# Eight-core decoder trunk: each panel's down projection moved behind the next panel's output projection

### What does this kernel compute?

```python
def reference(x, ...):                      # x (8, 2048, 1024), 2 layers
    for l in range(2):
        h = rmsnorm(x, g_mix[l])
        a_val, a_gate, b_u, b_v, c_q, c_k, c_v = split(h @ w_in[l])
        y_a = conformer_conv(a_val, a_gate, ...)          # causal depthwise conv, width 31, layernorm, silu
        y_b = chunked_sgu(b_u, b_v, ...)                  # gelu, layernorm, 128x128 position mixing, gate
        y_c = stick_breaking_attention(c_q, c_k, c_v)     # 8 heads of 64, strictly causal
        y = concat([_rms(y_a), _rms(y_b), _rms(y_c)]) * g_out[l]
        x = x + y @ w_out[l]
        h = rmsnorm(x, g_ffn[l])
        up = causal_dwconv(h @ w_up[l], ffn_conv_w[l], ffn_conv_b[l])     # width 3
        gate, val = split(up)                             # 2816 channels each
        x = x + (silu(gate) * val) @ w_down[l]
    return rmsnorm(x, g_final)
```

### What does the change do?

In the plan, the down projection of panel q-1 no longer follows its up projection; it comes after the output projection of panel q and its norm, ahead of the up projection of panel q. The gating unit and convolution of panel q+1, which ran inside the up projection, are spread over that down projection (panel 1's stay in the first up projection). The norm for the next input projection, which ran inside the down projection, runs in the last steps of the up projection. Attention beats are dealt out by a table of shares. A panel's final scalings are eight plan steps and not one, and part of the final norms moves into the down projection of panel 6. The reloaded residual tiles use other slots of gv, and each cast has a semaphore of its own.

```diff
--- before.py
+++ after.py
@@ -40,6 +40,8 @@
 DENSE = (5, 6, 7)
 NU, NL, NP, NA, NSQ = 4, 3, 2, 2, 3
 NG = 4
+SHARE = (dict(out=0.2, down=0.0, up=0.6, inp=0.2), dict(out=0.14, down=0.26, up=0.4, inp=0.2),
+         dict(out=0.14, down=0.3, up=0.5, inp=0.06), dict(out=0.14, down=0.3, up=0.56, inp=0.0))
 NTAP = 62
 WIN_COLS = ((256, 384, 0, 128), (512, 640, 768, 896), (1536, 1664, 1792, 1920), (2048, 2176, 2304, 2432),
             (1024, 1152, 1280, 1408))
@@ -185,7 +187,10 @@
     r = p.rs(0, s, 1.0 / D, ("h", h0 + 8) if which != "fin" else ("fin", 8 * (p.n_fin + 1)))
     yield
     if which == "fin":
-        p.add("finmul", q=q, r=r, source=source)
+        for m in range(8):
+            p.add("finmul", q=q, r=r, m=m, source=source)
+            if m < 7:
+                yield
         p.n_fin += 1
         p.add("fst", q=q, n=p.n_fin, source=source)
     else:
@@ -420,7 +425,15 @@
     casts = iter([(0, i) for i in range(5, 26)] + [(1, i) for i in range(26)])
     att = [att_beats(p, q) for q in range(NQ)]
     left = [16 * (q % 4 + 1) + 1 for q in range(NQ)]
-    ahead = [round(0.16 * n) if q else 0 for q, n in enumerate(left)]
+    total = list(left)
+
+    def share(q, stage):
+
+        if q >= NQ or q == 0:
+            return 5 if q == 0 and stage == "inp" else 0
+        part = SHARE[0 if q == 1 else 3 if q == NQ - 1 else 2 if q == 3 else 1][stage]
+        return round(total[q] * part)
+
     n_beat = [0]
 
     def cast_next(after=None):
@@ -450,49 +463,49 @@
             next(conv)
         if k % 4 == 3:
             cast_next(3 if k < 4 else 4 if k < 8 else 5 + k // 4 - 2)
+    extra = chain(sgu_steps(p, 0), conv, conv_tail_steps(p, 0))
+    nxt = norm_in_steps(p, 1, src)
+    n_extra = 20
+    for k in range(n_extra):
+        next(extra, None)
+        if k >= 8:
+            next(nxt, None)
+        beats(0, due(total[0] - share(0, "inp"), k, n_extra))
+    run(extra)
+    run(nxt)
     for q in range(NQ):
         more = q + 1 < NQ
-        extra = chain(sgu_steps(p, q), conv, conv_tail_steps(p, q))
-        n_extra = 20
-        total = left[q]
-        if more:
-            share_a = round(total * (0.2 if q != 3 else 0))
-            share_d = round(total * (0.42 if q != 3 else 0.5))
-        else:
-            share_a, share_d = 0, round(total * 0.42)
-        if q == 0:
-            nxt = norm_in_steps(p, 1, src)
-            share_a = 5
-            for k in range(n_extra):
-                next(extra, None)
-                if k >= 8:
-                    next(nxt, None)
-                beats(0, due(total - share_a, k, n_extra))
-            run(extra)
-            run(nxt)
-        else:
-            share_u = total - share_a - share_d
+        yc = yc_steps(p, q)
+        if q:
+            n_up = share(q, "up")
             ups = ffn_up_steps(p, q - 1)
             for k in range(44):
                 next(ups)
-                for _ in range(due(n_extra, k, 44)):
-                    next(extra, None)
-                if q == 1 and k % 4 == 0:
-                    cast_next()
+                if q == 1:
+                    for _ in range(due(n_extra, k, 44)):
+                        next(extra, None)
+                    if k % 4 == 0:
+                        cast_next()
                 if k == 4 and more:
                     src = load_panel(p, q + 1, "in")
-                beats(q, due(share_u, k, 44))
+                    nxt = norm_in_steps(p, q + 1, src)
+                if more and 37 <= k < 42:
+                    next(nxt)
+                    if k > 37:
+                        next(nxt)
+                if more:
+                    beats(q, due(n_up, k, 44))
+                elif k < 38:
+                    beats(q, due(n_up, k, 38))
+                else:
+                    beats(q, left[q])
+                    next(yc, None)
             run(ups)
-            run(extra)
-            nxt = norm_in_steps(p, q + 1, src) if more else iter(())
-            beats(q, 1)
-            for k, _ in enumerate(ffn_down_steps(p, q - 1)):
-                for _ in range(2):
-                    next(nxt, None)
-                beats(q, due(share_d - 1, k, 8))
-            run(nxt)
+            if q == 1:
+                run(extra)
+            if more:
+                run(nxt)
         src = load_panel(p, q, "re")
-        yc = yc_steps(p, q)
         conv = iter(())
         if more:
             conv = conv_steps(p, q + 1, 31)
@@ -500,7 +513,7 @@
                 if k >= 7:
                     next(conv)
                 if 8 <= k < 15:
-                    beats(q, due(share_a, k - 8, 7))
+                    beats(q, due(share(q, "inp"), k - 8, 7))
                 if k == 7 and q == 3 or k == 14:
                     beats(q, left[q])
                 if k > 15:
@@ -520,19 +533,33 @@
             next(conv, None)
             if k:
                 next(nf)
-                beats(q + 1, due(ahead[q + 1] if more else 0, k, 9))
+                beats(q + 1, due(share(q + 1, "out"), k, 9))
         next(nf)
         next(conv, None)
         next(nf)
         if more:
-            beats(q + 1, due(ahead[q + 1], 8, 9))
+            beats(q + 1, due(share(q + 1, "out"), 8, 9))
         run(nf)
         if more:
             p.add("xst", q=q, slots=p.wout[q])
             p.n_xst += 1
-    fin = fin_steps(p)
+            extra = chain(sgu_steps(p, q + 1), conv, conv_tail_steps(p, q + 1))
+        if not more:
+            fin = fin_steps(p)
+        if q:
+            n_down = share(q + 1, "down")
+            for k, _ in enumerate(ffn_down_steps(p, q - 1)):
+                if more:
+                    for _ in range(due(n_extra, k, 8)):
+                        next(extra, None)
+                    beats(q + 1, due(n_down, k, 8))
+                else:
+                    for _ in range(due(17, k, 8)):
+                        next(fin)
+            if more:
+                run(extra)
     for k, _ in enumerate(ffn_up_steps(p, NQ - 1)):
-        if k % 15 >= 4:
+        if k >= 3:
             next(fin, None)
     for _ in ffn_down_steps(p, NQ - 1):
         next(fin, None)
@@ -643,7 +670,7 @@
 
     def xl(q, n):
 
-        return gv[(22 * q + 18 + n % 2) % NG][:, 0, :]
+        return gv[(22 * q + 20 + n % 2) % NG][:, 0, :]
 
     def wview(n):
         job = jobs[n]
@@ -662,7 +689,7 @@
         w_landed = [sem("w_landed%d" % i) for i in range(3)]
         first_landed = [sem("first_landed%d" % i) for i in range(5)]
         kept = [sem("kept%d" % i) for i in range(5)]
-        cast_done = [sem("cast_done%d" % i) for i in range(26)]
+        cast_done = [sem("cast_done%d" % i) for i in range(52)]
         const_landed = [sem("const_landed%d" % i) for i in range(3)]
         pvec_landed = [sem("pvec_landed%d" % i) for i in range(2)]
         par_landed = [sem("par_landed%d" % i) for i in range(2)]
@@ -1046,8 +1073,8 @@
                     act.wait_ge(mul_done, n - NG + 1)
                 if g == 0 and which == 0:
                     act.wait_ge(hfix_done, q + 1)
-                if q and g < 2 and which == 0:
-                    act.wait_ge(xl_stored[g], 16 * (f["xl"] // 2))
+                if q and 2 <= g < 4 and which == 0:
+                    act.wait_ge(xl_stored[g - 2], 16 * (f["xl"] // 2))
                 act.wait_ge(bank_full[s.bank], s.full)
                 act.activation(out=halo[:, which, g, :], in_=bank(s.bank)[:, 510:512],
                                func=AF.Copy).then_inc(t0_done, 1)
@@ -1115,10 +1142,9 @@
                 dve.wait_ge(rs_ready, f["r"])
                 kind, what = f["source"]
                 buf = xf[what % 2] if kind == "spare" else xp
-                for m in range(8):
-                    dve.scalar_tensor_tensor(out=buf[:, m, :], in0=buf[:, m, :], scalar=pv(f["q"], PV_GL + m),
-                                             in1=rs[0][:, :], op0=ALU.mult,
-                                             op1=ALU.mult).then_inc(fin_done, 1)
+                m = f["m"]
+                dve.scalar_tensor_tensor(out=buf[:, m, :], in0=buf[:, m, :], scalar=pv(f["q"], PV_GL + m),
+                                         in1=rs[0][:, :], op0=ALU.mult, op1=ALU.mult).then_inc(fin_done, 1)
 
             rolled = [0]
 
@@ -1316,7 +1342,7 @@
         def _(pool):
             def cast(l, i):
                 src, dst, n = weights(ALL_TILES[i][0], l, ALL_TILES[i][1])
-                pool.dma_start(out=dst, in_=src).then_inc(cast_done[n], 16)
+                pool.dma_start(out=dst, in_=src).then_inc(cast_done[26 * l + n], 16)
 
             def setup(f):
                 if f["l"] == 0:
@@ -1375,7 +1401,7 @@
                     if job.kind == "in" and job.l == 0:
                         sp.wait_ge(kept[i], 16)
                     else:
-                        sp.wait_ge(cast_done[i], 16 * (job.l if job.kind == "in" else job.l + 1))
+                        sp.wait_ge(cast_done[26 * job.l + i], 16)
```

(2 more changed lines are left out.)

### Where does the old version spend its time?

How to read it: one execution, slowest core, us unless ns; L and a number is a source line. 1 busy time by engine, 2 the same in 40 slices (tenths; PEclk the granted TensorE clock), 3 DMA queues, 4 the chain that set the end, 5 groups by cost and what they waited for, 6 DMA issues and landing times.

```text
span 2845.3 us, 36492 instructions; the slowest of 8 cores (2818.9 to 2845.3 us)
## 1 busy us (share of the span) xinstructions
PE 2138.1 (75%) x9312; PEld 855.1 (30%) x9312; DVE 1622.6 (57%) x2301; ACT 1692.1 (59%) x2535; POOL 581.1 (20%) x552
## 2 busy tenths in 40 slices
PE   6568757587778878677777877798777887877786
PEld 2223223232233323223323423243222332322332
DVE  3546742276744757433774477548673576743572
ACT  2535655266775768764465357656677568976461
POOL 0201212022321223221021012211222113322120
PEclk8568888798899989899899989899899998999898
DMA  9978998864324212123422532252213421223443
GB/s 181 138 175 152 176 151 156 198 146 142 90 87 148 104 75 75 41 86 129 158 75 92 197 134 75 76 184 104 104 65 102 137 90 60 70 67 123 148 183 120
DMA packets 54869, 342.39 MB, mean 120 GB/s; under 512 B 6576, under 2 KB 7472, under 8 KB 30256
## 3 DMA queue, kind: packets, MB, share of 16 engines
q1 hardware_dynamic: 51696, 290.77, 30.3%
q0 software_dynamic: 2976, 49.29, 13.5%
HBM read 346.32 MB, written 87.03 MB: 152 GB/s over the span
## 4 chain that ended last, share of the span: by engine, by line
PE 41%; ACT 16%; DVE 15%; issue 13%; DMA 11%; POOL 2%; SPq 1%; DVEq 1%; ACTq 0%; another core or an unknown queue 0%; POOLq 0%
PE ps L884 12%; PE ps L895 9%; PE ps L786 4%; DVE gv L1287 4%; DVE gv L1283 4%; DMA xs<-gv 4%; ACT u L1015 3%; PE ps L868 3%; DMA wb<-s_up 3%; ACT lt L1023 3%; ACT pt L1031 2%; PE ps L761 2%; PE ps L841 2%; PE ps L818 2%; PE ps L837 2%
## 5 line engine op out<-in xcount | busy, mean ns | idle before, releaser
L884 PE MATMUL ps<-h,wb 128*128 128x512 bf16 x2816 | 747.6, 417 | 254.7 <-DVEq L1296 170.9
L1340 POOL TENSOR_SCALAR u<-u 128x1024 f32<-128x1024 f32 (+2 forms) x320 | 321.7, 1005 | 1594.8 <-ACT u L1015 1594.8
L1250 DVE TENSOR_TENSOR at<-u,pt 128x1024 bf16<-128x1024 f32 (+2 forms) x320 | 345.0, 1080 | 375.3 <-ACT pt L1031 351.5
L884 PEld LDWEIGHTS ps<-h,wb 128*128 128x128 bf16 x2816 | 276.9, 104 | 683.4 <-issue 457.6
L1031 ACT ACTIVATE pt<-ps 128x1024 f32<-128x1024 f32 (+2 forms) x320 | 287.0, 897 | 254.5 <-PE ps L841 251.4
L1162 DVE SCALAR_TENSOR_TENSOR acc<-hc,pvec,acc 128x512 f32<-128x512 f32 x480 | 381.1, 842 | 5.7 <-DVE gv L1287 5.7
L1283 DVE SCALAR_TENSOR_TENSOR gv<-ps,pvec,gv 128x511 f32<-128x511 f32 x352 | 262.7, 746 | 135.9 <-ACT gv L1054 119.3
L895 PE MATMUL ps<-actb,wb 128*128 128x512 bf16 x1408 | 330.8, 394 | 12.6 <-POOL actb L1352 12.3
L1352 POOL TENSOR_TENSOR actb<-gv 128x512 bf16<-128x512 f32 x176 | 231.7, 1334 | 519.0 <-ACT gv L1061 320.6
L1023 ACT ACTIVATE lt<-u 128x1024 f16<-128x1024 f32 (+2 forms) x320 | 296.3, 926 | 56.0 <-POOL u L1340 55.5
L1015 ACT ACTIVATE u<-ps 128x1024 f32<-128x1024 f32 (+2 forms) x320 | 284.3, 889 | 4.5 <-PE ps L824 4.5
(11 more groups left out here) (89 smaller groups left out, 1781.0 us busy)
## 6 DMA issues: line engine op xcount, KB each, us to landing
wb<-s_up SPq DMA_DIRECT2D x88, 1024.0 KB, 4.9
wb<-s_down SPq DMA_DIRECT2D x64, 704.0 KB, 4.6
wb<-s_in SPq DMA_DIRECT2D x35, 1024.0 KB, 6.8
s_up<-w_up POOLq DMA_DIRECT2D x22, 1024.0 KB, 18.9
xp<-x SPq DMA_DIRECT2D x8, 2048.0 KB, 17.6
wb<-s_out SPq DMA_DIRECT2D x16, 1024.0 KB, 5.3
xp<-xs SPq DMA_DIRECT2D x8, 2048.0 KB, 9.5
xs<-xp SPq DMA_DIRECT2D x7, 2048.0 KB, 7.1
```

What stands on the lines that cost most here:

```text
L884: ins = pe.matmul(bank(s.bank), lhsT=wv[:, k, c:c + 128], rhs=h[:, k, :], start=(k == 0), stop=(k == 7))
L1250: dve.tensor_tensor(out=at[t.n % NA][:, :, t.c0:512], in0=u[t.n % NU][:, :, t.c0:512], in1=pt[t.n % NP][:, :, t.c0:512], op=ALU.mult).then ...
L1340: pool.tensor_scalar(out=ap, in0=ap, scalar1=U_MAX, scalar2=0.0, op0=ALU.min, op1=ALU.max).then_inc(u_ok, 1)
```

### What were the times without the change?

| what | value |
|---|---|
| time, median of 3 runs | 2932.17 us (2840.51 to 2985.8) |
| profiled execution | 2846.9 us, span of its slowest core 2845.3 us |
| spans of the 8 cores | 2818.9 to 2845.3 us |
| TensorE busy | 2138.1 us (75%), 9312 matmuls |
| VectorE busy | 1622.6 us (57%) |
| ScalarE busy | 1692.1 us (59%) |
| GpSimd busy | 581.1 us (20%) |
| granted TensorE clock, by core | 0.879 to 0.890 |
| chain of waits | PE 41%, ACT 16%, DVE 15%, issue 13%, DMA 11% |

### What did the forecast say?

No engine was taken as full; TensorE's waits between stages bound the time. From 2846.9 us, 55 + 30 - 36 + 20 + 12 + 10 = 91 us saved gave 2756, shaded to 2765 us, range 2690 to 2845.

### Faster or slower?

The kernel now needs 0.98% more time.

The changed kernel took 2871.61 us (median of 12 runs) against 2843.1 us of the kernel before (12 runs): a ratio of 1.0098, with a 95% interval of 1.0064 to 1.0132. It is about 1% slower. The ratio, like those of the experiments, counts fast executions only; in the others the cores of one die or both show a lower granted clock, and the time is some per cent longer. Its profiled execution took 2874.3 us; the spans of its eight cores ran from 2830.3 to 2872.3 us.

The account below looks back on a forecast made before the run.

Parts of the forecast that it names:

- the first down projection: The first down projection, 119 us among weight casts against 82 for a later one, should save some 20 us when moved later.
- The first joint: Up to down projection: the wait for all 22 gated tiles, 8 us idle, goes; seven panels save about 55 us.
- the output's joint: Output projection with its norm: the down projection runs while norm and scalings finish, 5 us for six panels, 30 us saved.
- The new joint ahead of the input projection: Up to input projection: scalings overwrite h only after the last up matmul, about 6 us six times, 36 us given back.
- What the units free: Gating unit and convolution leaving the up projection free VectorE and accumulator banks, perhaps 2 us a panel, 12 us saved.
- The tail: The end of the kernel, with one joint hidden and the scalings split, saves 10 us.
- The rival: About 20 more beats in up projections cost 3 us each, down projections return nothing: 60 us added, 2870 us; slower 0.08.

### Why was the prediction wrong?

The forecast was 2765 us, 91 us saved by its sum and shaded a little; the kernel took 2871.6 us against 2843.1, 1% slower. The kernel became slower mainly because weight casts travelled with attention into the first up projection, where TensorE waits 23.5 us longer for weights (point 1); the saving did not come because the wait that the move was to remove came back at a joint that the forecast had put at nothing, as 78 us of gaps between down and up projections (point 2). Point by point:

1. **What travels with attention was not looked at; this is the main cause of the slower outcome.** The prediction saw the first down projection leave a stretch full of weight casts and put 20 us on that. That projection took 80 us there and 86 at its new place, so the term gave nothing; the 119 us it was read from hold the way to the input projection too. Nor did the prediction see that casts are issued by attention beats: the change puts 20 beats of panel 1, not 10, into the first up projection, and with them by the plan 21 casts for 16. The first up projection went from 175 to 231 us, and TensorE's wait for weights in it from 29.0 to 52.5 us (medians of the cores): 23.5 us, where the kernel lost 28.5 in all and its median core 17 (2835.2 to 2852.6). With nothing altered but the number of beats between casts, the kernel took 0.992 of the kernel before instead of 1.0098 (some 50 us; 38.5 us on the median core), the first up projection 189.5 us, that wait 7.6 us, and on the slowest cores a load landed after 13.4 us instead of 47.3. That cures more than the change had harmed, for the wait is now 21 us shorter than in the kernel before. So the 0.8% by which this kernel beats the one before is not the worth of the move alone; what fewer casts would do for the kernel before no run shows.

2. **The first joint was put down to one wait of two, and the joint between down and up projection at nothing; this is the step that failed.** The forecast took 85 us off for two joints (55 for up to down, 30 for the norm behind the output projection, which the down projection was to cover) and gave 36 back for one (up to input projection), 49 net. Between panels 1 and 7 all the gaps between stages sum to 181 us before and 156 after: 25 us, not 49. Before, 73 us lay between up and down, 61 between output and up, 40 behind the down projections and 7 between input and output. After, 42 lie between output and down, 78 between down and up, 29 between up and input projection and 6 between input and output. So the output's joint gave 19 of its 30 us, and the 73 us behind the up projections went, but 78 us between down and up projection took their place, where the forecast had nothing. It had read 8 us of idle time a panel as the wait for the 22 gated tiles. In the kernel before, that idle time ends with another wait, for the square sums of the next panel's convolution (timeline: start us, us, instruction, idle before it):

```profile
2149.91 1.26 POOL L1352 TENSOR_TENSOR actb<-gv 128x512 bf16<-128x512 f32 x1 [0.95 <-ACT gv L1061]
...
2151.79 1.29 PE L761 MATMUL ps<-sqr,onesR 128*128 128x512 f32 x2 [7.37 <-ACT sqr L921]
```

The last gated tile is there at 2151.17, 0.6 us before the squares are. So two chains end almost together at that joint, and the change did away with only one of them: with the gating unit and convolution alone moved, 54 of the 73 us stayed. The other chain, the convolution's, goes through ScalarE, TensorE and VectorE in turn and ends behind whatever stage holds it. TensorE's idle time for its squares in the gaps was 43.6 us between up and down projection before, 34.9 between down and up projection in the changed kernel, 34.4 between up and input projection with the units put back into the up projection, and 27.3 between down and input projection with the units alone moved. Here is TensorE at such a joint of the changed kernel, from the timeline (start us, us, instruction, idle before it):

```profile
2053.49 0.64 PE L881 MATMUL ps<-at,v_sb 128*64 128x512 bf16 x2
2059.77 1.28 PE L788 MATMUL ps<-sqr,onesR 128*128 128x512 f32 x2 [5.65 <-ACT sqr L948]
```

It stands still for 5.65 us and waits for squares on ScalarE, which has a table load (1.28 us), two silus and attention ahead of them. With the convolution's last part put back into the up projections the gaps between down and up fell from 78 to 42 us; the up projections paid more than that for it (1.0094 of the kernel before, for 0.992 with the same casts).

3. **The new joint ahead of the input projection was seen, and its 36 us are about right.** With the scalings written aside, so that the input projections' wait for h fell from 40.5 to 10.8 us, the kernel took 0.9924 instead of 1.0098: some 49 us, and 33 on the median core (the two kernels were not timed side by side). The run leaves out the new h, but keeps the eight scalings as work. The mechanism was right, but the pace of 0.57 us a scaling was misread from a piece of a chain: none took less than 0.73 us in the kernel before, and in the changed kernel three of them took 4.10 us.

4. **What the units free was put at 12 us, and what they cost in the down projection at nothing.** In the middle, TensorE's waits within the up projections, most of them for banks, fell from 167 to 66 us (median core, idle before an up matmul that follows another), eight times the guess. In the down projections and the gaps behind them 51 us of waits for square sums (35 of them those of point 2), 21 for the gating unit and 17 for the convolution's sum are new. The forecast also put at nothing that the squares of the next input norm move from the down into the last up steps: TensorE had not waited for them in the down projections, and now waits some 10 us in each of five up projections, as here:

```profile
2186.33 0.54 PE L788 MATMUL ps<-sqr,onesR 128*128 128x512 f32 x1 [3.85 <-ACT sqr L948]
```

No run takes that part back alone. TensorE's idle time between panels 1 and 7 came out at 448.0 us against 447.6. Yet the two moves belong together: with the units back in the up projection the changed kernel took 1.0251, and with the units alone moved, in the kernel before, it took 1.0249. So moving the units returned 1.5% of what moving the down projection, with its casts, had cost.

5. **The tail was right.** The end was forecast to give 10 us. From the last output projection to the end the kernel took 207.9 us before and 246.4 after, with a down projection of 43.8 us and a gap of 4.4 us more in it: some 10 us saved.

6. **The rival had the right side for another reason.** It feared that some 20 more beats in the up projections would cost 3 us each, because taps hold the banks, and ended at 2870 us; those waits fell, so that it came within 2 us of the measured time is luck. Beats did travel also into the input projections (33 of panels 2 to 6, for 25), which grew by 50 us together: some 22 us of that is idle time and the rest busy. How much of the busy time is beats, no run separates.

### What carries over to other kernels?

When work is moved in a program-ordered plan, list what is issued by its counter as well (casts, loads, stores), and price that where it lands: here casts tied to attention beats made TensorE wait 23.5 us longer for weights, most of the 28.5 us that the kernel lost. A joint that vanishes is a saving only after every new neighbour has been walked through; ask of each new pair of stages which chains end between them and on which engine, and before booking a wait look whether a second chain ends just behind the first. Idle time that an engine loses in one stage should be looked for, by what it waits on, in the next one before it is booked.

### What did the runs show of the hardware?

A load on the sync queue lands much later beside many casts: the same 1024 KB tile took 4.9 us in the median of all 88 loads of the kernel before. In and around the first up projection it took 13.4 us beside 16 casts in 197 us (the changed kernel with a cast at every fourth beat of panel 1), 32.5 beside 17 in 179 us (the kernel before) and 47.3 beside 21 in 240 us (the changed kernel), although the transfers moved bytes at 142, 164 and 145 GB/s. The three stand in the order of the share of the 16 DMA engines' time that the packets of the casts' queue took: 53.6, 65.9 and 70.8%.

Eight scalings of h on VectorE took 7.41 us, 0.93 us a piece, where GpSimd was multiplying at the same time: six took 0.74 to 0.75 us, and the two that ran beside most of GpSimd's two products 1.75 us each. Timeline of the changed kernel, both engines:

```profile
2217.13 7.41 DVE L1137 SCALAR_TENSOR_TENSOR h<-xp,pvec,rs 128x512 bf16<-128x512 f32 x8
...
2217.99 3.35 POOL L1378 TENSOR_TENSOR actb<-gv 128x512 bf16<-128x512 f32 x2 [0.95 <-ACT gv L1088]
```

Over the run one such scaling took 735 ns at least, 744 in the median and 1753 at most. The Trainium skill's page "SBUF — State Buffer", section "Terms", says that VectorE and GpSimd take turns on a shared port pair, held for a whole instruction. The stretch above fits that; no run here isolates it.
